# Joined hi and lo products for five projections of the two-tile cores, and the squares behind the first splits

## The edit

On cores with two tiles, the jobs of u, za, zb, ga and gb use a whole bank of 512 columns in two halves. One matmul with w_hi takes x_hi and x_lo together (512 columns), and one with w_lo adds its 256 columns to the second half. ScalarE copies the second half to SBUF, VectorE adds the first half to it, waits for that, and multiplies by the row scale as before. At the start, ScalarE makes all squares after the last of the first splits, and VectorE sums them after the last low part, on every core.

```diff
+        self.halved = ("u", "za", "zb", "ga", "gb") if self.n == 2 * P else ()
...
     split_x(0)
     split(0)
-    square(0)
     split_x(1)
     split(1)
-    square(1)
     split_x(2)
-    square(2)
     split_x(3)
     split(2)
     split(3)
-    square(3)
+    for c in range(PARTS):
+        square(c)
...
     rest_of_x(1)
     rest_of_weight(1)
-    add_square(1)
     rest_of_x(2)
-    add_square(2)
     rest_of_x(3)
     rest_of_weight(2)
     rest_of_weight(3)
-    add_square(3)
+    for c in range(1, PARTS):
+        add_square(c)
...
-        elif kind == "u":
+        if kind in plan.halved:
+            act.wait_ge(s.job_done, j + 1)
+            if kind == "zb":
+                act.wait_ge(s.gated, i + 1)
+            elif kind == "ga":
+                act.wait_ge(s.gated, KT + i + 1)
+            place = slot[{"u": "u", "za": "m", "zb": "m", "ga": "mh", "gb": "o"}[kind]][:, i]
+            act.activation(place, m.job_bank[j][:, 2 * P:4 * P], ACT.Copy).then_inc(s.low_copied, 1)
+        if kind == "u":
...
+            if kind in plan.halved:
+                dve.wait_ge(s.low_copied, plan.halves_of[j])
+                dve.tensor_tensor(by_tile(place), own_ps, by_tile(place), ALU.add).then_inc(s.halves_added, 1)
+                dve.wait_ge(s.halves_added, plan.halves_of[j])
+                own_ps = by_tile(place)
             ins = dve.tensor_tensor(by_tile(place), own_ps, own_rstd, ALU.mult)
...
-                pe.matmul(place, w_hi, hi, start=start, stop=False)
-                pe.matmul(place, w_hi, lo, start=False, stop=False)
-                ins = pe.matmul(place, w_lo, hi, start=False, stop=stop)
+                if kind in plan.halved:
+                    halves = m.job_bank[j].rearrange("p (h t c) -> p h t c", h=2, t=2)
+                    if stop:
+                        pe.matmul(halves[:, 1], w_lo, hi, start=False, stop=False)
+                    ins = pe.matmul(halves, w_hi, m.x_both[:, :, k, plan.own], start=start, stop=stop)
+                    if not stop:
+                        pe.matmul(halves[:, 1], w_lo, hi, start=False, stop=False)
+                else:
+                    pe.matmul(place, w_hi, hi, start=start, stop=False)
+                    pe.matmul(place, w_hi, lo, start=False, stop=False)
+                    ins = pe.matmul(place, w_lo, hi, start=False, stop=stop)
```

More of the change, by code:

```diff
@@ L366, in count @@
         self.v_halves = {j: n + 1 for n, j in enumerate(e[1] for e in self.events if e[0] == "evac" and self.jobs[e[1]][0] == "vv")}
+        self.halves_of = {j: n + 1 for n, j in enumerate(e[1] for e in self.events if e[0] == "evac" and self.jobs[e[1]][0] in self.halved)}
         self.last_x_job = max(j for j, (kind, _, _, _) in enumerate(self.jobs) if kind in ("k", "q", "v", "vv"))
@@ L542, in __init__ @@
         x = words("x", 2 * keys * KT * P, dt=F32R).rearrange("p (t h k c) -> p h k t c", h=2, k=KT, c=P)
-        self.x_hi_all, self.x_lo_all = x[:, 0], x[:, 1]
+        self.x_both, self.x_hi_all, self.x_lo_all = x, x[:, 0], x[:, 1]
         self.x_hi, self.x_lo = self.x_hi_all[:, :, 0:tiles], self.x_lo_all[:, :, 0:tiles]
@@ L570, in __init__ @@
         self.x_hi, self.x_lo = (x[:, :, 0:keys] for x in (first.x_hi_all, first.x_lo_all))
+        self.x_both = first.x_both
         self.rstd_flat = words("rstd", keys * P)
@@ L668, in __init__ @@
         self.gelu_done = sem("gelu_done")
+        self.low_copied, self.halves_added = sem("low_copied"), sem("halves_added")
         self.v_half_done = sem("v_half_done")
```

## What the kernel has to compute

```python
h = rms_norm(x, norm_in)                     # x: (1, 2048, 1024) float32
proj = einsum('bsd,de->bse', h, w_in)        # nine parts of 1024 columns
u, v, za, q, k, vb, zb, ga, gb = split(proj)
u = gelu(u); v = rms_norm(gelu(v), norm_v)
y_a = chunked_spatial_gating(u, v, w_s, b_s) * silu(za)
y_b = stick_breaking_attention(q, k, vb) * silu(zb)      # 8 heads of 128, causal
merged = sigmoid(ga) * (y_a @ w_o_gmlp) + sigmoid(gb) * (y_b @ w_o_sb)
return rms_norm(x + merged @ w_out, norm_final)
```

## Baseline

| what | us |
|---|---|
| median of 3 runs | 643.17 (643.0 to 643.33) |
| profiled execution: its own time, span | 639.97, 638.2 |
| span of cores 0 to 3 | 629.1, 601.8, 638.2, 617.8 |
| span of cores 4 to 7 | 623.6, 599.6, 597.4, 629.1 |
| core 2: PE busy | 627.8 (98%) |
| core 2: PE weight load busy | 552.1 (87%) |
| core 2: DVE, ACT, POOL busy | 292.3 (46%), 227.6 (36%), 147.9 (23%) |

### Profiler output for the unedited kernel

The page is one execution under the profiler, slowest core; times in us unless marked ns, Lnnn a source line. Parts: engine busy times, 40 slices in busy tenths (PEclk is TensorE's granted clock), DMA queues, the critical chain, the costliest instruction groups (busy, mean ns, idle before and its releaser), DMA issues.

```text
span 638.2 us, 9567 instructions; the slowest of 8 cores (597.4 to 638.2 us)
## 1 busy us (share of the span) xinstructions
PE 627.8 (98%) x3898; PEld 552.1 (87%) x3898; DVE 292.3 (46%) x473; ACT 227.6 (36%) x366; POOL 147.9 (23%) x140
## 2 busy tenths in 40 slices
PE   8999999999999999999999999999999999999995
PEld 4788897797988887888888888899899999999984
DVE  3678353534123313232321442256437676566652
ACT  6546224403122202132111232245564456454422
POOL 0000016524220302340030501010018993000000
PEclk9999999999999999999999999999999999999998
DMA  8640013001100101100101020086654555566551
GB/s 235 233 131 1 0 68 132 1 34 33 67 1 1 67 1 67 37 30 1 50 17 67 1 67 0 1 284 210 199 166 165 165 188 179 190 176 184 195 176 66
DMA packets 18515, 62.03 MB, mean 97 GB/s; under 512 B 2082, under 2 KB 3106, under 8 KB 18466
## 3 DMA queue, kind: packets, MB, share of 16 engines
q1 hardware_dynamic: 18178, 60.84, 29.1%
q10 hardware_dynamic: 288, 0.52, 0.2%
HBM read 60.31 MB, written 1.05 MB: 96 GB/s over the span
## 4 chain that ended last, share of the span: by engine, by line
PE 92%; DVE 2%; DMA 2%; issue 1%; ACT 1%; POOL 1%; SPq 0%; POOLq 0%; ACTq 0%
PE bank L1399 17%; PE bank L1401 17%; PE bank L1400 17%; PE bank L1388 16%; PE bank L1390 7%; PE bank L1465 4%; PE bank L1440 4%; PE bank L1448 2%; DMA first_x_raw<-x_parts 1%; PE bank L1333 1%; PE bank L1334 1%; PE bank L1335 1%; PE bank L1387 1%; PE bank L1359 1%; PE bank L1358 1%
## 5 line engine op out<-in xcount | busy, mean ns | idle before, releaser
L1399 PE MATMUL bank<-first_x_r,first_w_r 128*128 128x256 f32 (+1 forms) x480 | 165.5, 345 | 1.4 <-POOL first_w_r L990 0.7
L1388 PE MATMUL bank<-first_w_r,first_x_r 128*128 128x512 f32 x448 | 162.5, 412 | 0.0
L1401 PE MATMUL bank<-first_x_r,first_w_r 128*128 128x256 f32 (+1 forms) x480 | 156.7, 326 | 0.0
L1400 PE MATMUL bank<-first_x_r,first_w_r 128*128 128x256 f32 (+1 forms) x480 | 156.5, 326 | 0.0
L1390 PE MATMUL bank<-first_w_r,first_x_r 128*128 128x256 f32 x392 | 109.8, 280 | 0.0
L1399 PEld LDWEIGHTS bank<-first_x_r,first_w_r 128*128 128x128 f32 x480 | 91.3, 190 | 13.2 <-issue 5.7
L1400 PEld LDWEIGHTS bank<-first_x_r,first_w_r 128*128 128x128 f32 x480 | 91.3, 190 | 10.4 <-issue 3.6
L1401 PEld LDWEIGHTS bank<-first_x_r,first_w_r 128*128 128x128 f32 x480 | 91.1, 190 | 7.9
L1388 PEld LDWEIGHTS bank<-first_w_r,first_x_r 128*128 128x128 f32 x448 | 81.1, 188 | 18.2 <-issue 3.6
L897 ACT ACTIVATE core_a<-bank 128x512 f32<-128x512 f32 (+2 forms) x40 | 19.7, 492 | 172.6 <-PE bank L1440 172.6
L1390 PEld LDWEIGHTS bank<-first_w_r,first_x_r 128*128 128x128 f32 x392 | 74.0, 189 | 5.8 <-issue 3.6
(11 more groups left out here) (154 smaller groups left out, 943.9 us busy)
## 6 DMA issues: line engine op xcount, KB each, us to landing
first_raw<-w_all SPq DMA_DIRECT2D x56, 512.0 KB, 4.3
core_raw<-w_all SPq DMA_DIRECT2D x36, 512.0 KB, 4.4
core_x_raw<-x_parts SPq DMA_DIRECT2D x8, 512.0 KB, 7.6
first_x_raw<-x_parts SPq DMA_DIRECT2D x4, 512.0 KB, 9.4
first_raw<-w_first SPq DMA_DIRECT2D x4, 512.0 KB, 10.9
core_x_raw<-x_parts SPq DMA_DIRECT2D x4, 256.0 KB, 3.0
core_u<-x_rows SPq DMA_DIRECT2D x2, 512.0 KB, 5.8
core_w_s<-w_s SPq DMA_DIRECT2D x1, 512.0 KB, 7.8
```

The source lines that it names most:

```text
L1388: ins = pe.matmul(halves, x_hi, m.ring_both[:, :, pair, k], start=start, stop=stop)
L1399: pe.matmul(place, w_hi, hi, start=start, stop=False)
L1400: pe.matmul(place, w_hi, lo, start=False, stop=False)
L1401: ins = pe.matmul(place, w_lo, hi, start=False, stop=stop)
```

## Measured

The edit cost 1.9% of the run time.

The changed kernel takes 655.56 us (median of 26 executions) against 643.04 us of the kernel before in as many; with the executions left out in which one die was slower than the other at a lower clock, it takes 1.0191 times as long, 95% interval 1.0165 to 1.0217. It is slower, where 642.0 us was forecast.

What follows compares the result with a forecast made beforehand. The prediction took TensorE on core 2, the slowest core (busy 627.8 of 638.2 us), as the bound. It summed 643.2 - 2.4 (joined products) + 1.2 (later squares) = 642.0 us, range 639.6 to 645.0.

Steps and rivals of the forecast that it cites:

- The gain of the joined products: Joined jobs on core 2's TensorE: one matmul and weight load fewer, 0.06 us per job, 2.4 us for 40 jobs.
- Copy and addition counted as nothing: Added copy on ScalarE and add on VectorE, some 0.5 us each: counted as nothing, given 36% and 46% busy and several banks.
- the strongest way to the other side: Full 2 us at the start, plus serial copy, add, multiplication delaying weight splits; TensorE waits some 3 us in gate stages: 645.8 us.
- The squares: At the start, the sum ends at about 25 to 26 us instead of 24.1; added TensorE wait 1 to 2 us, likeliest 1.2.
- The part of the chip: Cores 0 and 7 end at 629.1 us and would become the bound only after a gain of 9 us.

## Looking back

### Why the prediction was wrong

**What cost the time.** On core 2, which has two tiles and was the slowest before, the joined jobs made the kernel slower through the way their result leaves PSUM. With the joined products alone, the squares left in place, the kernel took 0.8% longer (646.27 us against 640.69) and core 2's span was 643.5 us; without the copy and the addition of the second half it was 636.0 us. So the longer evacuation cost 7.5 us, three times what the joined products gave. With the copy kept and VectorE's addition left out, and with it the wait for the addition and the second reading from SBUF, the span was 637.2 us. The later squares cost another 3.0 us by themselves (643.69 us against 640.69). That makes 5.6 + 3.0 = 8.6 us on the kernel's time, and the changed kernel measured again took 647.51 and 649.50 us in the two executions in which no pair of cores ran at a lower clock, against 640.53 us for the kernel before. In the first 26 the six executions without such a pair took 647.85 to 652.47 us; that the median of all was 655.56 us came with such pairs, whose cause stays open.

**The gain of the joined products: right.** The prediction took 0.06 us per job from two kinds of job of the kernel before, 2.88 and 2.82 us, and 2.4 us for 40 jobs. A joined job takes 2.82 us in the kernel after, and with the joined matmuls alone core 2's span fell by 2.2 us and the time by 2.3.

**Copy and addition counted as nothing: the step that failed.** The prediction put ScalarE's copy and VectorE's addition at nothing, from busy shares of 36% and 46% over the whole span and from the banks between them and TensorE. Neither decides. In the gate stages (za, zb, ga and gb) a job holds ScalarE for copy, wait, sigmoid and weight split, one after the other, and the wait holds VectorE's addition, its wait for itself and the multiplication; in every second za job also the low part of a weight, which VectorE does first. Of such a row of 3.07 us in za ScalarE is busy for only 1.64 us (from start to start, sigmoid 0.33, split 0.95, and the copy's 0.36), and idle time inside the row can't be used by the split behind it. In za the row is still shorter than TensorE's 3.23 us per job, so what the addition takes there is the time in which ScalarE would catch up: at the first zb job the copy started 3.00 us behind the job's last step, and without the addition 0.55 us. In zb the row takes 4.14 us per job against 2.81 us of TensorE, and 3.50 us without the addition; by the last zb job ScalarE was 12.29 us behind instead of 5.34. Free banks don't help, for what came late was not a bank but the low part of a weight: TensorE waited 3.5 us for it in the zb stage, and not at all with the addition left out. The prediction named this chain as the strongest way to the other side, with some 3 us; it cost more, because the end of u was late too (1.5 us) and the granted clock fell to 0.83 for 10 us behind the waits (1.7 us by an estimate from that window).

**The squares: right in kind, too small.** The prediction put the end of the sum of the squares at 25 to 26 us instead of 24.1 and counted 1.2 us, by the argument that VectorE's work stays the same. The sum ended at 26.2 us on core 2, TensorE's wait for it rose from 0.47 to 2.69 us, and the new order alone cost 3.0 us. VectorE's work is the same, but it stood still: its first addition waited 0.67 us for a square that began behind the DMA of the last weight, and the last square in turn waited for that addition to free its buffer.

**The clock: left out.** The prediction priced waits by their length alone. Behind the pause of 2.69 us the granted clock of core 2 was 0.67 and then 0.50 (the lower level, 1.2 GHz) for 2 us each, and the matmuls behind it took 3.94 us, against 2.33 us for the same ones with only the squares moved. With matmuls put into that pause it stayed at 1.00. By length alone it is not certain: a pause of 1.92 us in the zb stage lowered the clock of core 2 to 0.50 (526 to 528 us), while with only the squares moved it stayed at 1.00 behind a pause of 2.44 us. The Trainium skill, "TensorE: Matmul & The Clock Gate", section "HAM oscillation — how this bites in real kernels", describes this for waits on a DMA: a wait between matmuls lets the clock drop, and the next work starts at half rate. The trace of the changed kernel agrees, for a wait on VectorE, with 0.50 from 28 to 30 us.

**The part of the chip.** The prediction took cores 0 and 7, which ended at 629.1 us, for out of play. In the profile of the changed kernel cores 6 and 7 ended 24 us later than before, and core 7 was the slowest, while their clock was held at 0.81 for some 150 us; in executions without that they ended near 602 and 632 us. That was not foreseen, and its cause stays open. The kernel before has long executions too (eight of its 26 took 646.57 to 720.47 us), so it is not shown that the change brings them on.

### What to carry to other kernels

Before an operation is moved from the engine that bounds the kernel to others, write down one job's row on each of those engines, with every wait inside it, and compare the row's length, not the engine's busy share, with the bounding engine's time per job, stage by stage. A row that is too long costs nothing while the work prepared ahead lasts, and then the bounding engine waits; here what ran out was the weight split standing in the same queue, with ScalarE 12.29 us behind, where 5.34 us did no harm. And a first reduction that TensorE must wait for comes before operands of products that it doesn't yet need: put behind them it cost 3.0 us here.

### What the runs showed of the hardware

The multiplication by the row scale now reads both inputs from SBUF. VectorE in the changed kernel, core 2, grouped by line (busy us, mean ns of one):

```profile
L1175 DVE TENSOR_TENSOR core_m<-core_m,core_rstd 128x256 f32<-128x256 f32 x16 | 9.9, 619 | 0.6
...
L1175 DVE TENSOR_TENSOR core_mh<-core_mh,core_rstd 128x256 f32<-128x256 f32 x8 | 3.4, 425 | 0.3
```

The same operation takes 619 ns in the mean (425 to 1070) in the za and zb stages, where GpSimd is at work (8.09 us of the 10 from 520 to 530 us), and 425 ns in the ga stage, where it is idle for the most part (busy for 0.00 us from 550 to 560 us). With one input from PSUM, in the run without the addition, it took 421 ns in the za and zb stages too. The Trainium skill, "SBUF — State Buffer", section "SBUF: two separate sides", says that a VectorE operation with two SBUF inputs and a GpSimd operation that reads SBUF exclude each other for a whole instruction. These rows agree. ScalarE waits for this multiplication, so the 0.2 us lengthen its row too.

The granted clock of core 7 in the profile of the changed kernel (the columns of the windows above):

```profile
40.00:180.00 140.00, 139.46 (x651) 117.56 (x650) 58.53 (x104) 36.13 (x62) 45.11 (x39) 0.81 0.15 46
200.00:320.00 120.00, 119.78 (x640) 100.41 (x639) 47.37 (x86) 33.44 (x58) 38.74 (x35) 1.00 0.16 45
```

It was held at 0.81, between the two levels, for 140 us and then released, with TensorE as busy as before; core 6 showed 0.81 and 0.99 in these windows, cores 4 and 5 of the same die 1.00 in both. The Trainium skill, "TensorE: Matmul & The Clock Gate", section "Seeing it yourself", tells of a limit that takes a whole die to 13/16 (0.81) while the load lasts. The level agrees with this trace; that it takes the whole die, and lasts as long as the load, does not.
